# Decay matrices of a chunked delta rule formed one tile ahead, with two attention reductions and the output norms moved along VectorE's queue

### Which function is being tuned?

```python
def gated_delta_chunked(q, k, v, g, beta, S0, chunk):
...
    gam = jnp.cumsum(g, axis=-1)
...
    decay = jnp.exp(jnp.where(causal, gam[..., :, None] - gam[..., None, :], -jnp.inf))
    kb = k * beta[..., None]
    A = jnp.where(strict, jnp.einsum('bhncd,bhnjd->bhncj', kb, k) * decay, 0.0)
    eye = jnp.eye(chunk, dtype=A.dtype)
    rhs = jnp.concatenate([v * beta[..., None], kb * jnp.exp(gam)[..., None]], axis=-1)
    sol = lax.linalg.triangular_solve(eye + A, rhs, left_side=True, lower=True, unit_diagonal=True)
    u, w = sol[..., :dv], sol[..., dv:]
    qk = jnp.where(causal, jnp.einsum('bhncd,bhnjd->bhncj', q, k) * decay, 0.0)
    qg = q * jnp.exp(gam)[..., None]
    kd = k * jnp.exp(gam[..., -1:] - gam)[..., None]
    gl = jnp.exp(gam[..., -1])
...
    def step(S, inp):
        u_c, w_c, qk_c, qg_c, kd_c, gl_c = inp
        v_new = u_c - jnp.einsum('bhcd,bhde->bhce', w_c, S)
        o = jnp.einsum('bhcd,bhde->bhce', qg_c, S) + jnp.einsum('bhcj,bhje->bhce', qk_c, v_new)
        S = S * gl_c[..., None, None] + jnp.einsum('bhcd,bhce->bhde', kd_c, v_new)
        return S, o
```

### Which lines change?

Each engine gets a function `decay(n)`. For tile 0 it is called at the head of the stage, ahead of the decode queries; for tile t + 1 it is called within tile t: on TensorE between the output projection that follows the state products and level 4, on VectorE between `denominators(t, 1)` and `fill(t, 4)`, on ScalarE behind the shares at level 4. The column of sums goes into another part of bank 6, and level 4's second round waits until VectorE has copied it out (`v_gC`). `kdec` gets an input of its own, `kdN`, and its exponential stays at the turn. `largest(t, 0)` moves from the turn to behind `fill(t, 0)`, `largest(t, 1)` from ahead of `fill(t, 1)` to behind `fill(t, 2)`, with their exponentials on ScalarE. `outputs(t - 1)` comes behind the sums of squares, `gated(t - 1)` behind `fill(t, 0)` and `gated_out(t - 1)` behind `fill(t, 1)`. One of the three projection steps ahead of level 1 goes behind it, and the scaling of the state goes ahead of the decays. The last tile, which has no tile after it, is taken out of the loop and written out.

```diff
--- before.py
+++ after.py
@@ -928,6 +928,7 @@
         xT2 = mem.take(KD, P)
         ss16, m16, r16 = mem.take(16), mem.take(16), mem.take(16)
         ss8, m8, r8, egam, kdec, eglS, gam8, rqp, rq2, bet, betn, rk2, kab = (mem.take(NH) for _ in range(13))
+        kdN = mem.take(NH)
         mx, mm_, nm_, es_, den, rcp = ([mem.take(GQA) for _ in range(2)] for _ in range(6))
         ssx, msx, rsx = mem.take(1), mem.take(1), mem.take(1)
         LV = 5
@@ -1014,29 +1015,28 @@
                     g.wait_ge(S("sz_in"), 16 * t + 16)
                     g.tensor_tensor(slots(gz), natural(szst), slots(bm(normB, NH)), ALU.mult).then_inc(S("gz"), 1)
 
-                def tile(t, first=False):
+                def tile(t, first=False, last=False):
                     if not first:
                         gate(t - 1)
...
                     g.tensor_copy(MT, bm(cst[:, C_EYE:C_EYE + HD], NH)).then_inc(S("eye"), 1)
                     rms_pow("k", r16[:, NH:], m16[:, NH:], NH, t)
+                    rms_pow("q", r16[:, 0:NH], m16[:, 0:NH], NH, t)
                     if not first:
                         rms_pow("o", r8, m8, NH, t - 1)
-                    rms_pow("q", r16[:, 0:NH], m16[:, 0:NH], NH, t)
+                    if not last:
+                        g.wait_ge(S("gam_ps"), t + 1)
+                        sums(t + 1)
                     R = DEC if first else P
                     rms_pow("x", rsx[0:R], msx[0:R], 1, t)
-
-                def next_sums(t, n):
-                    g.wait_ge(S("gam_ps"), t + 1)
-                    sums(n)
 
                 g.memset(qblk, 0.0).then_inc(S("qblk0"), 1)
                 sums(0)
                 tile(0, first=True)
-                with g.Fori(1, NT) as t:
-                    next_sums(t - 1, t)
+                with g.Fori(1, NT - 1) as t:
                     tile(t)
+                tile(NT - 1, last=True)
                 gate(NT - 1)
                 rms_pow("o", r8, m8, NH, NT - 1)
                 rms_pow("x", rsx, msx, 1, NT)
@@ -1184,8 +1184,22 @@
                     chain(V.reciprocal(rD[0:PR], dD[0:PR]))
                     V.tensor_scalar(sD[0:PR], sD[0:PR], rD[0:PR], None, ALU.mult).then_inc(S("pD"), 1)
 
-                def tile(t, R, dst, first=False):
+                def decay(n):
+                    v.wait_ge(S("gc_ps"), n + 1)
+                    gB = flat(4, 2).rearrange("p (h i) -> p h i", i=P)
+                    V.tensor_copy(gam8, bank(6)[:, 4 * HD:4 * HD + NH]).then_inc(S("v_gC"), 1)
+                    v.wait_ge(S("v_gC"), n + 1)
+                    if not isinstance(n, int) or n > 0:
+                        v.wait_ge(S("kdec"), n)
+                    v.wait_ge(S("gam_ps"), n + 1)
+                    V.tensor_tensor(kdN, gB[:, :, P - 1], gam8, ALU.subtract).then_inc(S("kd_in"), 1)
+                    for h in range(NH):
+                        ins = V.scalar_tensor_tensor(E_[:, h], gB[:, h], gam8[:, h:h + 1], cst[:, C_NEG:C_NEG + P], ALU.subtract, ALU.min)
+                    ins.then_inc(S("D"), 1)
+
+                def tile(t, R, dst, first=False, last=False):
                     if first:
+                        decay(0)
                         decode_queries()
                         v.wait_ge(L("biasS"), 64)
                     else:
@@ -1201,17 +1215,6 @@
                         decode_shares()
                     else:
                         corrected_second(t - 1)
-                    largest(t, 0)
-                    v.wait_ge(S("gam_ps"), t + 1)
-                    gB = flat(4, 2).rearrange("p (h i) -> p h i", i=P)
-                    V.tensor_copy(gam8, bank(6)[:, 0:NH]).then_inc(S("v_gC"), 1)
-                    v.wait_ge(S("v_gC"), t + 1)
-                    V.tensor_tensor(kdec, gB[:, :, P - 1], gam8, ALU.subtract).then_inc(S("kd_in"), 1)
-                    for h in range(NH):
-                        ins = V.scalar_tensor_tensor(E_[:, h], gB[:, h], gam8[:, h:h + 1], cst[:, C_NEG:C_NEG + P], ALU.subtract, ALU.min)
-                    ins.then_inc(S("D"), 1)
-                    if not first:
-                        outputs(t - 1)
                     v.wait_ge(S("sq"), t + 1)
                     sq16 = sq.rearrange("p (h d) -> p h d", d=HD)
                     for name, i in (("k", 1), ("q", 0)):
@@ -1221,7 +1224,7 @@
                         scale = 1.0 if i else float(HD)
                         V.tensor_scalar(m16[:, mine], ss16[:, mine], scale, scale * EPS, ALU.mult, ALU.add).then_inc(S("m_" + name), 1)
                     if not first:
-                        gated(t - 1)
+                        outputs(t - 1)
                     v.wait_ge(S("r_k"), t + 1)
                     V.tensor_tensor(rk2, r16[:, NH:], r16[:, NH:], ALU.mult).then_inc(S("v_rk2"), 1)
                     V.tensor_tensor(kab, m16[:, NH:], r16[:, NH:], ALU.mult).then_inc(S("v_kab"), 1)
@@ -1239,39 +1242,45 @@
                     V.tensor_tensor(ATo[HB[0]], G[HB[0], :, HB[1]], E_[HB[0], :, HB[1]], ALU.mult).then_inc(S("ATo"), 1)
                     fill(t, 0)
                     if not first:
+                        gated(t - 1)
                         state(t - 1)
+                    largest(t, 0)
+                    fill(t, 1)
+                    if not first:
                         gated_out(t - 1)
-                    largest(t, 1)
-                    fill(t, 1)
                     if first:
                         v.wait_ge(S("wr"), 32)
...
                     V.tensor_tensor(QK, flat(4, 2).rearrange("p (h i) -> p h i", i=P), E_, ALU.mult).then_inc(S("QK"), 1)
                     fill(t, 2)
+                    largest(t, 1)
                     v.wait_ge(S("vraw"), t + 1)
                     v.wait_ge(S("v_kab"), t + 1)
                     V.tensor_tensor(vtok, vraw, bc(kab, HD), ALU.mult).then_inc(S("vtok"), 1)
+                    fill(t, 3)
                     denominators(t, 0)
-                    fill(t, 3)
-                    denominators(t, 1)
                     v.wait_ge(S("egam"), t + 1)
                     v.wait_ge(S("kS_ps"), t + 1)
                     V.tensor_tensor(slots(tmpk), kqS_ps[:, :, 0], slots(bc(egam, HD)), ALU.mult).then_inc(S("v_kS"), 1)
                     V.tensor_tensor(slots(tmp), kqS_ps[:, :, 1], slots(bc(egam, HD)), ALU.mult).then_inc(S("v_qS"), 1)
+                    V.tensor_tensor(Sst, Sst, bc(eglS[:, 0:4], HD), ALU.mult).then_inc(S("v_S"), 1)
+                    denominators(t, 1)
+                    if not last:
+                        decay(t + 1)
                     fill(t, 4)
                     residual(t, R)
...
                     v.wait_ge(S("vtok"), t + 1)
                     V.tensor_tensor(r_, vtok, tmpk, ALU.subtract).then_inc(S("r"), 1)
-                    V.tensor_tensor(Sst, Sst, bc(eglS[:, 0:4], HD), ALU.mult).then_inc(S("v_S"), 1)
                     fill(t, 5)
                     mean_rows(t, R)
...
 
                 tile(0, DEC, lg[0:DEC, NT, :], first=True)
-                with v.Fori(1, NT) as t:
+                with v.Fori(1, NT - 1) as t:
                     tile(t, P, lg[:, bass.ds(t - 1, 1), :].rearrange("p a n -> p (a n)"))
+                tile(NT - 1, P, lg[:, NT - 2, :], last=True)
                 keep_query_norms(NT - 1)
                 corrected(NT - 1)
                 second_rows(NT - 1)
@@ -1324,8 +1333,17 @@
                         ins = A.activation(sA[g][:, i, :], sA[g][:, i, :], ACT.Copy, scale=rcp[g][:, i:i + 1])
                     ins.then_inc(S(f"pn{g}"), 1)
 
-                def tile(t, R, rows, first=False):
+                def decay(n):
+                    act.wait_ge(S("D"), n + 1)
+                    A.activation(egam, gam8, ACT.Exp)
+                    gL = flat(4, 2).rearrange("p (h i) -> p h i", i=P)[:, :, P - 1]
+                    A.activation(eglS[0:HD, 0:4], gL[0:HD, 0:4], ACT.Exp)
+                    A.activation(eglS[HD:P, 0:4], gL[HD:P, 4:8], ACT.Exp).then_inc(S("egam"), 1)
+                    A.activation(E_, E_, ACT.Exp).then_inc(S("E"), 1)
+
+                def tile(t, R, rows, first=False, last=False):
                     if first:
+                        decay(0)
                         act.wait_ge(S("xD"), 1)
                         A.activation(sD[0:PR], sD_ps, ACT.Exp, bias=mD[0:PR], accum_out=dD[0:PR])
                         A.activation(eD[0:PR], eD[0:PR], ACT.Exp).then_inc(S("eD"), 1)
@@ -1339,13 +1357,10 @@
                     if first:
                         act.wait_ge(S("oD_ps"), 1)
                         A.activation(oD, oD_ps, ACT.Copy).then_inc(S("oD"), 1)
-                    act.wait_ge(S("D"), t + 1)
-                    A.activation(egam, gam8, ACT.Exp)
-                    gL = flat(4, 2).rearrange("p (h i) -> p h i", i=P)[:, :, P - 1]
-                    A.activation(eglS[0:HD, 0:4], gL[0:HD, 0:4], ACT.Exp)
-                    A.activation(eglS[HD:P, 0:4], gL[HD:P, 4:8], ACT.Exp).then_inc(S("egam"), 1)
```

(47 more changed lines are left out.)

### What does the profiler show before the change?

The page is one execution under the profiler, slowest core; times in us unless marked ns, Lnnn a source line. Parts: engine busy times, 40 slices in busy tenths (PEclk is TensorE's granted clock), DMA queues, the critical chain, the costliest instruction groups (busy, mean ns, idle before and its releaser), DMA issues. The chain is left out here.

```text
span 1292.1 us, 23338 instructions
## 1 busy us (share of the span) xinstructions
PE 1204.7 (93%) x8639; PEld 904.4 (70%) x8639; DVE 762.4 (59%) x1367; ACT 580.4 (45%) x1050; POOL 197.1 (15%) x270
## 2 busy tenths in 40 slices
PE   5999999998999999999999959799999999989996
PEld 4568999997577676776776635676777666656775
DVE  2323555555674756747648337577777667755564
ACT  3321322431444334434443213677777667764332
POOL 0000000001121111211211102132332222210000
PEclk9999999998999899999999879899999999999998
DMA  6212236525122030230320139499999999953651
GB/s 214 76 56 72 75 91 182 155 68 173 46 73 87 16 101 7 94 98 3 101 75 10 49 113 399 150 348 380 376 371 384 366 363 375 346 203 117 211 177 69
DMA packets 92091, 215.52 MB, mean 167 GB/s; under 512 B 14963, under 2 KB 57675, under 8 KB 79102
## 3 DMA queue, kind: packets, MB, share of 16 engines
q1 hardware_dynamic: 74222, 171.92, 38.0%
q10 hardware_dynamic: 8320, 26.07, 5.4%
q0 software_dynamic: 9504, 16.93, 3.5%
HBM read 184.91 MB, written 45.69 MB: 178 GB/s over the span
## 5 line engine op out<-in xcount | busy, mean ns | idle before, releaser
L1831 DVE SCALAR_TENSOR_TENSOR expert_parts<-expert_weights,lasting,expert_parts 128x512 fp32r<-128x512 f32 x264 | 181.7, 748 | 45.9 <-ACT expert_parts L1823 31.9
L802 PE MATMUL psum<-split_parts 128*128 128x344 f32 x1224 | 196.4, 321 | 0.0
L1775 PE MATMUL psum<-expert_parts,row_parts 128*128 128x512 f32 x792 | 191.7, 398 | 4.1 <-DVE row_parts L1804 3.8
L802 PEld LDWEIGHTS psum<-split_parts 128*128 128x128 f32 x1224 | 193.9, 188 | 1.0 <-issue 0.6
L1823 ACT ACTIVATE expert_parts<-expert_weights,lasting 128x512 fp32r<-128x512 f32 x264 | 173.0, 713 | 28.3 <-DMA expert_weights<-in_w_up 15.6
L1775 PEld LDWEIGHTS psum<-expert_parts,row_parts 128*128 128x128 f32 x792 | 147.9, 190 | 35.3 <-DVE row_parts L1804 4.0
L1793 PE MATMUL psum<-expert_weights,experts 128*128 128x512 f32 x264 | 119.1, 594 | 4.6 <-DMA expert_weights<-in_w_down 3.3
L1447 PE MATMUL psum<-mix 128*128 128x512 f32 x256 | 119.2, 610 | 0.7 <-ACT mix L1313 0.7
L1498 PEld LDWEIGHTS psum<-mix 64*64 64x64 f32 x2560 | 84.8, 134 | 40.7 <-issue 40.5
L1498 PE MATMUL psum<-mix 64*64 64x64 f32 x2560 | 95.8, 221 | 13.5 <-DVE mix L1150 6.5
L1008 POOL TENSOR_TENSOR mix<-mix,lasting 128x8 f32<-128x8 f32 (+2 forms) x33 | 44.0, 1341 | 312.9 <-DVE mix L1106 233.7
(11 more groups left out here) (398 smaller groups left out, 1744.6 us busy)
## 6 DMA issues: line engine op xcount, KB each, us to landing
expert_weights<-in_w_gate SPq DMA_DIRECT2D x33, 1024.0 KB, 10.4
expert_weights<-in_w_up SPq DMA_DIRECT2D x33, 1024.0 KB, 21.3
expert_weights<-in_w_down SPq DMA_DIRECT2D x33, 1024.0 KB, 15.3
project<-in_w_in SPq DMA_DIRECT2D x18, 512.0 KB, 4.9
expert_weights<-ye_d SPq DMA_DIRECT2D x16, 512.0 KB, 7.3
conv_out_d<-project ACTq DMA_DIRECT2D x12, 512.0 KB, 3.1
mix<-conv_out_d SPq DMA_DIRECT2D x8, 768.0 KB, 7.4
until_mixed<-in_x_prompt SPq DMA_DIRECT2D x8, 512.0 KB, 4.6
```

The costliest lines, as they stand in the source:

```text
L802: mm = nc.tensor.matmul(thirds(u)[:, b], w[:, u, k, :], x[:, k, b * TB:(b + 1) * TB], start=(i == 0 and k == 0), stop=(i == 2 and k == KD ...
L1775: mm = nc.tensor.matmul(bank(2 + s.v), x[s.v][:, k, :], w[:, k], start=(k == 0 and i == 0), stop=(k == KD - 1 and i == 2))
L1831: mm = nc.vector.scalar_tensor_tensor(wguL[:, k].rearrange("p (i n) -> p i n", i=2), wgu[s.u][:, :, k], g_ffn[:, k:k + 1], wguH[:, k].bitc ...
```

### How long did it take before?

| | |
|---|---|
| time, median of 3 runs | 1296.78 us (1294.73 to 1299.82) |
| profiled execution: time, span | 1293.97 us, 1292.1 us |
| mean granted TensorE clock | 0.973 |
| busy share of the span: PE, DVE, ACT, POOL | 93%, 59%, 45%, 15% |
| one tile of the loop, from one `solve_first` to the next (471.43 to 522.76 us) | 51.33 us |
| 430 to 670 us, all inside the loop: PE busy, DVE busy | 230.03 us, 159.63 us of 240 |
| start of the mixing stage on TensorE | 309.80 us |

### Faster or slower?

Run time went up by 1.1%.

| | before | after |
|---|---|---|
| time, median | 1294.28 us (9 runs, 1286.97 to 1301.48) | 1308.39 us (9 runs, 1302.71 to 1317.55) |
| ratio | | 1.0109, 95% interval 1.0076 to 1.0142 |
| profiled execution: time, clock | 1293.97 us, 0.973 | 1317.55 us, 0.964 |
| one tile of the loop at full clock | 51.33 us | 52.0 us |

The account below looks back on a forecast made before the run. TensorE was taken as the limit in the loop, with only its idle time to win: 8.4 us gained over seven tiles less 5 us lost in the first tile gives 3.4 us net, so 1293 us, range 1286 to 1301.

Parts of the forecast that it names:

- The tile gets 1.2 us shorter: Each loop tile: removed gap and stretch, less a new wait, gain 1.2 us a tile, 8.4 us over seven tiles.
- The wait of 0.95 us ahead of level 2: TensorE's largest gap in a loop tile, ended by VectorE's transposition; it was to go, gaining 0.95 us.
- the stretch of levels 2 and 3: Level 2 takes 2.73 us against 2.40 undisturbed, level 3 alike; removal was to gain 0.33 and 0.3 us.
- The forecast's 0.3 us for level 3: In each loop tile, 0.3 us added to the gain for level 3, taken to be stretched like level 2.
- A new wait of about 0.4 us for the state: Level 1's second round would wait for the state, now behind the norms, costing about 0.4 us a tile.
- The decode chain starts 6.3 us later, and 5 us are lost: First tile: decode scores start at 320 us instead of 313.66, 6.3 later; 1.2 come back, so 5 us lost.
- TensorE's matmuls stay the same, so only idle time counts: In the loop TensorE's matmul count is unchanged in a 51.3 us tile, so only its idle time can be won.
- counter-case of 1304 us: State and level 1 collide more, or fill 4 waits 1 to 2 us a tile; about 1304 us; slower: 0.15.

### Why was the prediction wrong?

All runs of each kernel, with the mean of its clocks (and its standard error); "turns" are the turns between tiles in its one profiled execution at which the clock fell to 0.50 for 10 us or more, of seven. The two kernels "decays ahead, old order" have GpSimd's product at the tile's end and tile 0's decays in their old place:

| kernel | VectorE and ScalarE order | runs | mean clock | mean us | tile at full clock, us | turns |
|---|---|---|---|---|---|---|
| before | old | 69 | 0.9738 (0.0005) | 1292 | 51.33 | 1 |
| decays ahead, old order | old | 10 | 0.9727 (0.0014) | 1291.9 | 50.9 | 1 |
| the same, projection step moved | old | 10 | 0.9747 (0.0010) | 1290.8 | 51.1 | 0 |
| **the change** | new | 9 | 0.9676 (0.0012) | 1309.0 | 52.0 | 3 |
| GpSimd's product at the tile's end | new | 10 | 0.9693 (0.0013) | 1297.8 | 50.8 | 2 |
| tile 0's decays in their old place | new | 10 | 0.9702 (0.0007) | 1303.0 | 52.0 | 2 |
| the state ahead of the norms | new | 10 | 0.9653 (0.0010) | 1301.3 | 50.6 | 3 |
| these three together | new | 10 | 0.9662 (0.0012) | 1295.9 | 50.3 | 0 |
| the three, projection step back | new | 10 | 0.9690 (0.0017) | 1293.9 | 50.8 | 2 |
| the three, wide matmuls added at the turn | new | 4 | 0.9630 (0.0018) | 1313.3 | 52.1 | 3 |
| new order alone, decays at the turn | new | 10 | 0.9654 (0.0009) | 1297.5 | 50.4 | 2 |

A few long runs don't make the lower clock: without its two longest runs "these three together" has 0.967 and "projection step back" 0.971.

Within one kernel a clock lower by 0.001 goes with 1.17 us more (one slope fitted to all the runs). A single fall fits it: 10.2 us at half clock lower the mean of a 1,300 us run by 0.0039 and cost 4.6 us. By this slope, at a common clock of 0.970, the kernel before takes 1296 us and the changed one 1306: about 10 us of the difference are work and waits (standard error about 1), and the clock, 0.9738 against 0.9676, adds 0.0062 / 0.001 x 1.17 = 7 us. The largest single cause is the place of GpSimd's product: with it alone back at the end of the tile the kernel took 1296.6 us instead of 1308.4. The second is the lower clock that comes with the new order of VectorE's and ScalarE's work.

**"The tile gets 1.2 us shorter": wrong in sign, and the step that failed.** The wait of 0.95 us ahead of level 2 and the stretch of levels 2 and 3 were to go, for a new wait of 0.4 us. The wait of 0.95 us went, but four new ones came, 1.61 us in sum. The tile got 0.66 us longer (51.33 to 51.99), 4.0 us over the six tiles of the loop. Only the last tile, which makes no decays and no product for a tile behind it, got shorter: 48.85 us at full clock against 51.34, of which about 2.0 are the decay matmuls. The prediction looked at what VectorE and TensorE would do and left out that the change also moves GpSimd's product `gU` (1.90 us, 128x1024) from the end of the tile, where VectorE idles, to the middle, where TensorE waits for VectorE. There it starts 0.01 us ahead of the negation of the largest scores, which then takes 1.90 us instead of 0.17 in each loop tile. Fill 1 ends 1.7 us late, level 2 is stretched, and `turn_out` waits 0.56 us for the product `QK`, which stands behind fill 1 and the gated output. The forecast's 0.3 us for level 3 didn't come either: it took 2.73 us before and 2.74 after. With that product alone put back at the tile's end the negation took 0.17 us, the tile 50.8 us and the kernel 1296.6 us. This fits a rule of the Trainium skill (SBUF — State Buffer, "Who interferes with whom"): VectorE and GpSimd share one pair of SBUF ports, and an instruction that needs it waits out the other's whole instruction. The profile agrees by length and by start, and also in the kernel with the state ahead of the norms, where the negation started 0.32 us before the product and took 0.17 us.

**"A new wait of about 0.4 us for the state": right in kind, too small.** It was 0.63 us, and with the rest of level 1's delay TensorE lost about 0.8 us there: level 1 begins 3.69 us earlier in the tile than before, the projection step that now follows it takes 1.7 of these, and the `QK` matmuls behind both should begin 2.0 us earlier but begin 1.15 earlier. With GpSimd's product at the end of the tile and the state first, the tile took 50.3 us. There the tile was 1.0 us shorter than before, so most of the forecast gain of 1.2 us was to be had, only not in this kernel.

**"The decode chain starts 6.3 us later, and 5 us are lost": first half right, second too large.** From GpSimd's memset to the decode scores the time went from 3.63 us (310.03 to 313.66) to 9.88 (310.95 to 320.83), 6.25 us more. But the loss at tile 1 was 5.0 us (54.5 to 59.5 behind the memset), and about 2.0 of these are tile 1's decays, which tile 0 now makes and the last tile no longer does. So the decays ahead of the decode step cost about 3 us, and the kernel with tile 0's decays alone put back was 2.9 us faster than the changed one at the same clock. At the token transpositions (L1542 before, L1564 after) the chain was only 2.0 us behind. Two things had given the rest back. The half clock of the stage's first microseconds now fell on the decays (3.76 us instead of 1.96) and left the decode scores at full speed (1.96 us instead of 3.67), and the 2.0 us of decay matmuls no longer stood between the scores and the transpositions.

**"TensorE's matmuls stay the same, so only idle time counts": true at one clock, and the clock was not the same.** The prediction had no term for it. All eight kernels with the new order of VectorE's and ScalarE's work have a mean clock of 0.963 to 0.970, all three with the old order 0.973 to 0.975. In the profiled executions the clock fell at 17 of 56 turns with the new order and at 2 of 21 with the old. Each such fall began 0.9 to 1.6 us behind the start of the back substitution and lasted 10.2 us (13.7 in two), and one cost 4.6 us in a pair of tiles of the changed kernel (56.6 against 52.0). The turns alone are too few to tell the two groups apart; the mean clocks of the runs do. Making the decays ahead does not do it: with the old order the clock stayed at 0.973, the kernel took 1291.3 us and was level with before (0.9998, 0.9959 to 1.0036). The new order alone, with the decays at the turn, took 1297.2 us at 0.965 though its tile was 1.0 us shorter. A shorter tile is not what lowers the clock either: the clock was at 0.968 in the changed kernel, whose tile is longer. Two guesses at the mechanism fell: wide matmuls put back in the place of the decay matmuls left the clock at 0.963, and the projection step moved alone left it at 0.975. The kernels "the same, projection step moved" and "these three together" differ in nothing but VectorE's and ScalarE's order, and have 0.9747 and 0.9662; on the chips on which they ran the kernel before had 0.9729 and 0.9742. That this order lowers the clock is shown; why is open. Between the runs of one kernel the clock varies too (0.961 to 0.975 in the kernel with the three edits), so a single profile tells little about it.

**The sum.** 4.0 us in the six tiles of the loop and 5.0 in the head, less 2.5 in the last tile, make 6.5 of the 10 us at equal clock. Part of the remaining 3 may be pauses of TensorE with nothing to wait for, in the first two tiles: one of 1.92 us in the profiled execution of the changed kernel, none longer than 0.65 us in that of the kernel before. The rest is not accounted for. With the clock's 7 us the whole is 17 us between the means over all runs, where the medians of nine runs each differ by 14.1. The prediction had named a counter-case of 1304 us: that the state and level 1 collide by more than it took, or that fill 4 waits behind the decays, so that only the lost head remains. Its first half happened; fill 4 didn't hold TensorE, for the projection behind level 4 covered the decays.

### What carries over to other kernels?

When an operation of GpSimd moves, look at what VectorE does at its new place: a large elementwise product there can hold a VectorE instruction of a few numbers for its own whole length, and on the critical engine's path that is a wait of its own. Sort runs by the granted clock before reading a gain or loss under 1%: here 7 of 17 us of the loss were clock, and a kernel whose tile was 1 us shorter than before measured slower. A one-tile lead moves work from the last tile to the first: count both, here 5.0 us more at the head and 2.5 less at the end, before calling the head's part a loss.

### What did the runs show of the hardware?

- VectorE's `tensor_scalar` on 128x4 took 1.90 us beside a GpSimd product of 1.90 us that had started 0.01 us before it, and 0.17 us when it started 0.32 us ahead. In the kernel where it started ahead, masked copies with one operand in PSUM and transpositions ran beside the product at 0.41 to 0.45 us, as elsewhere. A GpSimd power of 128x8, which shows as 1.64 us, ran from 501.69 us on and did not hold VectorE's `tensor_tensor` at 503.11, which took 0.16 us. The Trainium skill (SBUF — State Buffer, "Who interferes with whom") says that a VectorE instruction with two SBUF inputs contends with a GpSimd instruction that reads SBUF. For this small operation the trace doesn't agree, though spans on GpSimd are rough; for the large product it does.
- TensorE's granted clock fell from 1.00 to 0.50 at the turn of a tile although the engine had not idled longer than 0.33 us in the 7 us before. Not every turn of the same stream had it. The Trainium skill (TensorE: Matmul & The Clock Gate, "What's actually happening") says that the gate follows how busy the array has lately been. The falls come at a stretch of narrow matmuls; no run here shows whether these are their cause, or what sets one turn apart from the next.
- TensorE paused for 1.9 to 2.7 us with nothing to wait for ("issue") in the profiled execution of six kernels (the change, and five variants), each time in tile 0 or 1, and the clock was at half for some microseconds with it or just behind it; the new order alone had a second pause, of 1.0 us. All six have the new order. In the kernel before and in the two others with the old order no such pause in this stage was longer than 0.65 us, but two kernels with the new order had none either. In the traces each of the seven pauses ends 1.2 to 1.5 us behind the end of a transfer of 16 KB on the queue that the page of the profile lists as "instruction" (q8): in the changed kernel the transfer ran from 399.44 to 400.51 us and the pause from 400.00 to 401.92. That TensorE waited for its own instructions is a guess from these times: such transfers also run without a pause (in the kernel before from 340.48 to 341.62 us), and no run tests it. The pauses are part of what the lower mean clock sums up.
